# Six PSUM banks instead of eight, and the scans moved ahead of the grid convolution, in one step of a conv / RG-LRU / MoE layer

## The edit

BANKS goes from 8 to 6, so tile n waits for the reader of tile n-6. Seven banks are allocated, since the MoE stage names banks 0 to 6. The tile modT moves from between yb3 and yb4 to before yb0, on TensorE and on ACT (with its copy and its DMA, which ACT now issues ahead of the two loads of x). On DVE, scans(0) moves ahead of conv_rnn(5 to 7), scans(1) ahead of conv_grid(0), scans(2) (and adaC5) ahead of times_gelu(0), and scans(3) ahead of conv_grid(1).

```diff
@@ -61,7 +61,7 @@
-    BANKS = 8
+    BANKS = 6
@@ -142,12 +142,10 @@
-    stream += [("adaC", 11)]
-    add_chunk("yb", 0)
-    stream += [("modT",)]
-    add_chunk("yb", 1)
-    add_chunk("ya", 0)
-    add_chunk("ya", 1)
+    stream += [("adaC", 11), ("modT",)]
+    for kind in ("yb", "ya"):
+        add_chunk(kind, 0)
+        add_chunk(kind, 1)
@@ -237,7 +235,7 @@
-        bank = [ctx.enter_context(nc.psum_tensor(f"bank{i}", [P, 512], F32)) for i in range(BANKS)]
+        bank = [ctx.enter_context(nc.psum_tensor(f"bank{i}", [P, 512], F32)) for i in range(BANKS + 1)]
@@ -825,8 +823,8 @@
             ada_columns(11)
+            transpose_mod()
             project("yb", 0, hs_hl, hs_split)
-            transpose_mod()
             project("yb", 1, hs_hl)
@@ -1226,16 +1224,15 @@
+            ps, free = tile(("modT",))
+            eng.activation(mod_rows, ps[0:2 * 4 * KD, 0:P], ACT.Copy).then_inc(free, 1)
+            wait_read(eng, ("modT",))
+            eng.dma_start(mod_dram[:, :], mod_rows).then_inc(mod_out, 16)
             eng.wait_ge(hs_split, KD)
             rows_of(x_rows[:, 0, :], x_prompt[0], x_again)
             rows_of(x_rows[:, 1:TT, :], x_sample[0].rearrange("(t p) d -> p t d", p=P), x_again)
             for k in range(KD):
                 feed_behind("yb", k)
-                if k == CT - 1:
-                    ps, free = tile(("modT",))
-                    eng.activation(mod_rows, ps[0:2 * 4 * KD, 0:P], ACT.Copy).then_inc(free, 1)
-                    wait_read(eng, ("modT",))
-                    eng.dma_start(mod_dram[:, :], mod_rows).then_inc(mod_out, 16)
@@ -1620,22 +1617,23 @@
             gate_inputs(0)
-            for h in range(4, KD):
+            conv_rnn(4)
+            scans(0)
+            for h in range(5, KD):
                 conv_rnn(h)
-            scans(0)
             gate_inputs(1)
+            scans(1)
             conv_grid(0)
-            scans(1)
             times_b(0)
             ada_columns(4)
             gate_inputs(2)
+            scans(2)
+            ada_columns(5)
             times_gelu(0)
-            ada_columns(5)
-            scans(2)
             ada_columns(6)
             gate_inputs(3)
+            scans(3)
             conv_grid(1)
-            scans(3)
             ada_columns(7)
             times_b(1)
```

## The program it belongs to

```python
mod = (jax.nn.silu(cond) @ p['w_ada'] + p['b_ada'])[:, None, :]
h = rmsnorm(x, p['g_norm1']) * (1 + sc1) + sh1
u = h @ p['w_in']
b_c, c_c, v_c, x_r, g_r, m_a, m_b = jnp.split(u, IN_SPLITS, axis=-1)
y_a = (b_c * conv_over_tokens(c_c * v_c, ...)) @ p['w_conv_out']
x_c = conv_over_tokens(x_r, p['rnn_conv_w'], ...) + p['rnn_conv_b']
#   rg_lru: r, i = sigmoid(x_c @ w_a + b_a), sigmoid(x_c @ w_x + b_x)   (8 heads, 2 directions)
#   log_a = -8 r softplus(-lam); a = exp(log_a); u = sqrt(1 - a^2) * (i * x_c); h = scan(a, u)
y_b = ((h_f + h_b).astype(h.dtype) * jax.nn.gelu(g_r)) @ p['w_rnn_out']
merged = jax.nn.sigmoid(m_a) * y_a + jax.nn.sigmoid(m_b) * y_b
x = x + g1 * (merged @ p['w_o'])
x = x + g2 * hier_moe(rmsnorm(x, p['g_norm2']) * (1 + sc2) + sh2)   # top-1 group, top-2 of 8 experts
```

## Where the time went without the edit

| | |
|---|---|
| median of 3 runs | 1033.16 us (1033.14 to 1033.22) |
| the profiled execution | 1033.22 us, its span 1031.5 us |
| PE busy | 937.8 us (91%), 4226 matmuls |
| DVE busy | 700.5 us (68%) |
| ACT busy | 569.7 us (55%) |
| POOL busy | 285.0 us (28%) |
| DMA | 294.97 MB, mean 286 GB/s |
| chain that ended last | PE 75%, DVE 13%, ACT 4%, issue 3%, SP queue 3%, DMA 2% |

### One profiled run, no edit

One profiled execution on the slowest core, in us unless ns is written; L12 is line 12 of the kernel. 1 busy time (PEld: TensorE's weight loads), 2 busy tenths in 40 slices (PEclk: granted clock), 3 DMA queues, 4 the chain that ended last, 5 costly groups with the idle time before them and its releaser, 6 DMA issues.

```text
span 1031.5 us, 12627 instructions
## 1 busy us (share of the span) xinstructions
PE 937.8 (91%) x4226; PEld 684.4 (66%) x4226; DVE 700.5 (68%) x881; ACT 569.7 (55%) x791; POOL 285.0 (28%) x214
## 2 busy tenths in 40 slices
PE   4499899998999999994899999999999999999980
PEld 2289797888999999444655656656656656566540
DVE  2389696859104442456788888887887888888835
ACT  4366536472334431311777677777767776776723
POOL 0235263635455553301011112112111211121010
PEclk9699899999999999995899999999999999999995
DMA  9992263646462656247589999999999999999804
GB/s 346 304 352 89 82 236 104 232 164 244 165 236 91 223 153 238 102 144 268 180 347 418 410 405 411 409 401 410 402 412 413 400 418 404 411 422 416 370 24 184
DMA packets 69162, 294.97 MB, mean 286 GB/s; under 512 B 8548, under 2 KB 19076, under 8 KB 56836
## 3 DMA queue, kind: packets, MB, share of 16 engines
q1 hardware_dynamic: 62740, 284.40, 71.5%
q0 software_dynamic: 5120, 6.31, 1.9%
q10 hardware_dynamic: 1264, 3.76, 1.0%
HBM read 290.20 MB, written 14.72 MB: 296 GB/s over the span
## 4 chain that ended last, share of the span: by engine, by line
PE 75%; DVE 13%; ACT 4%; issue 3%; SPq 3%; DMA 2%; POOL 0%; POOLq 0%; DVEq 0%; ACTq 0%
PE bank L936 21%; PE bank L919 13%; PE bank L920 12%; PE bank L796 7%; PE bank L798 6%; PE bank L797 6%; PE bank L845 3%; PE bank L909 2%; SPq L520 2%; DVE xcy L1504 2%; DVE lru L1558 1%; SPq L553 1%; ACT lru L1123 1%; DVE cp L1587 1%; DVE cp L1584 1%
## 5 line engine op out<-in xcount | busy, mean ns | idle before, releaser
L457 POOL TENSOR_TENSOR subs<-ring,subs 128x1024 fp32r<-128x1024 f32 x72 | 183.9, 2561 | 217.6 <-ACT subs L1046 217.6
L936 PE MATMUL bank<-ring,zT_buf 128*128 128x512 f32 x496 | 219.2, 595 | 0.0
L796 PE MATMUL bank<-h_hl,subs 128*128 128x384 f32 x512 | 177.7, 347 | 23.3 <-DVE h_hl L1482 14.7
L797 PE MATMUL bank<-h_hl,subs 128*128 128x384 f32 x512 | 175.0, 342 | 0.0
L798 PE MATMUL bank<-h_hl,subs 128*128 128x384 f32 x512 | 174.7, 341 | 0.0
L919 PE MATMUL bank<-subs,x_stack 128*128 128x512 f32 x384 | 162.5, 423 | 3.0 <-ACT x_stack L1310 1.7
L936 PEld LDWEIGHTS bank<-ring,zT_buf 128*128 128x128 f32 x496 | 91.9, 190 | 103.9 <-issue 103.8
L920 PE MATMUL bank<-subs,x_stack 128*128 128x512 f32 x384 | 154.1, 401 | 0.0
L513 DVE TENSOR_TENSOR subs<-ring,subs 128x1024 fp32r<-128x1024 f32 x96 | 112.2, 1222 | 25.5 <-ACT subs L1294 25.5
L796 PEld LDWEIGHTS bank<-h_hl,subs 128*128 128x128 f32 x512 | 98.0, 191 | 32.2 <-issue 18.2
L1046 ACT ACTIVATE subs<-ring 128x1024 fp32r<-128x1024 f32 x72 | 75.8, 1059 | 74.0 <-PE bank L798 66.6
(11 more groups left out here) (220 smaller groups left out, 1461.0 us busy)
## 6 DMA issues: line engine op xcount, KB each, us to landing
ring<-in_w SPq DMA_DIRECT2D x64, 2048.0 KB, 12.4
slot<-in_w SPq DMA_DIRECT2D x16, 2048.0 KB, 16.8
gate_w<-in_w SPq DMA_DIRECT2D x16, 2048.0 KB, 17.1
ring<-in_w_in SPq DMA_DIRECT2D x14, 2048.0 KB, 8.1
ring<-in_w_ada SPq DMA_DIRECT2D x12, 2048.0 KB, 20.0
ring<-in_w_rnn_out SPq DMA_DIRECT2D x2, 2048.0 KB, 7.8
ring<-in_w_conv_out SPq DMA_DIRECT2D x2, 2048.0 KB
ring<-in_w_o SPq DMA_DIRECT2D x2, 2048.0 KB, 7.9
```

What stands on the lines that cost most here:

```text
L457: eng.tensor_tensor(pair[:, 1], src, pair[:, 0].bitcast(F32), ALU.subtract).then_inc(done, 1)
L796: eng.matmul(ps[:, 0:T], pair[:, 1, k, :], x[:, 0, k, :], start=(k == 0), stop=False)
L797: eng.matmul(ps[:, 0:T], pair[:, 0, k, :], x[:, 1, k, :], start=False, stop=False)
L936: mm = eng.matmul(bank[4 + half][:, :], zT_buf[:, j * HALF:j * HALF + P], w[:, j, half * 512:(half + 1) * 512], start=(j == 0), stop=(j == ...
```

## A guess before measuring

PE, nearly full in both stages, was taken as the bound, passing first-stage delays on one for one. Terms -7.4 -2.4 -4.9 +9.8 +9.2 +5.2 +11.8 +6.4 = +27.7 on 1033.2 gave 1061 us; eight-in-ten range 1041 to 1070.

## On the chip

The edit cost 2.4% of the run time.

The change takes **1058.17 us** in the median (1056.67 to 1060.23, 4 runs), the kernel before 1033.19 (4 runs beside it): a ratio of 1.0239, 95% interval 1.0219 to 1.026. The forecast was 1061. The profiled execution has a span of 1056.8 us against 1031.5, so it is 25.3 us that have to be found; the sum made it 27.7. In what follows the lines of the change are those of before less 3 on DVE (L1575 is the L1578 of before) and less 2 on TensorE, ACT and POOL.

A forecast was written before the change was run, and what follows sets the result against it.

The forecast's parts named there:

- the three of before: PE's old first-stage waits, ahead of v0, at batch 2's third gate and at g4, all go: -7.4, -2.4, -4.9 us.
- c2: Near 100 us, PE waits 7.0 us for c2's weights from POOL and loses 2.8 by the clock: +9.8.
- b1: Near 147 us, PE waits 6.4 us for v0's bank, read behind scans(1), and loses 2.8 by the clock: +9.2.
- c5: Near 200 us, PE waits 3.5 us for c5's weights, held behind scans(2), and loses 1.7 by the clock: +5.2.
- b4: Near 246 us, PE waits 9.0 us for v4's bank, read behind scans(3), and loses 2.8 by the clock: +11.8.
- modT: Ahead of yb0, PE waits for DVE's read of adaC11 and transposes: 4.2 us, clock about 2.2: +6.4.
- The clock: Low PE clock after long waits: adds 2.8 us to waits above 4.5 us, 1.7 to those near 3.
- A: Rival, chance 0.18: banks cost nothing, scans run nearly undisturbed; b1 and b4 terms fall to 0 and 2: 1042 us.
- C: Rival, chance 0.12: much slower, all scans at 15.2 or 13.0 us, clock loss 2.8 each time: 1070 to 1075 us.
- B: Rival, chance 0.05: faster, the old waits go and the new stay short, if scans(0) took nothing: 1027 us.
- D: Rival, chance 0.03: no change, as the delays are made up later where PE waits for something else.
- The lock: DVE and POOL exclude each other for whole instructions: three POOL instructions add full length, making 14.5 us beside scans(1).

## Looking back

### Why the prediction came out as it did

The place and the releaser of all five waits stood as forecast, their length within 1 us, and the three of before went as forecast. The sizes, in the order of its parts (forecast, then measured):

- **c2** waits 7.0, 6.9. ACT's copy of xr7 began at 102.8 for a forecast of 103.1.
- **b1** waits 6.4, 7.3. Scans(1) took 15.3 where the prediction took 14: it counted three POOL instructions, and a fourth started at 146.46, inside the scans. The scans began at 136.7 for a forecast of 138.3, and PE was ready for b1 at 145.3 for 146.6, so that v0 was read only 0.5 us earlier than forecast and PE waited 0.9 longer. conv_grid(0) took 9.2, its lower bound, since POOL fell silent.
- **c5** waits 3.5, 3.1. Scans(2) took 9.2 for 8.9.
- **b4** waits 9.0, 8.0: the term that was most off in length. Scans(3) took 13.1, not 14, with three POOL instructions beside it. The prediction misread the rows that would have told three from four. In the kernel before, four POOL instructions fell into the 15.2 us of scans(2) (the last of three that ran to 191.92, and those from 193.15, 197.31 and 201.47), not "three of them back to back at its start", and three into the 13.1 of scans(1).
- **modT** waits 4.2, 3.9.
- **The clock** is the step that was wrong in kind. The rule "2.8 us for a wait above 4.5, 1.7 for one near 3" came from two waits. The five new ones lost 1.8, 2.7, 2.9, 1.5 and 1.9 us for waits of 6.9, 7.3, 3.1, 8.0 and 3.9: the dearest stands behind the shortest, the cheapest behind the longest. The forecast sum for it was 12.3, measured 10.8. Nor does the price belong to the tile: it changes from one execution to the next. The first window is behind the 6.9 us ahead of c2 with eight banks, the second behind the 4.55 us ahead of v0 in the run that only moves adaC7. But for the number of banks, both kernels are the same up to there as those of the windows 106.85:112.50 above and 118.60:124.50 of the earlier trace rows, where 23 and 18 matmuls ran:

```profile
107.27:112.92 5.65, 5.65 (x18) 0.50 0.36 105
118.38:124.28 5.90, 5.90 (x26) 0.76 0.01 3
```

So the same wait cost 1.8 us and then at least 2.6, the other 2.8 and then 1.5. Over the traces of all runs c2's 6.9 us cost 1.5 to 2.9 (eight traces) and c5's 3.1 us 1.4 to 2.9 (seven). The 1.5 us between the forecast sum and the measured one lie within this spread.

With waits of 30.1 forecast and 29.2 measured, the 2.4 us between 27.7 and 25.3 are 0.9 of waits and 1.5 of clock. PE's lateness at adaR4, adaR6 and adaR8 was 0.8, 8.2 and 15.0 us where the sum had +2.4, +9.2 and +14.4.

**The rivals.** A said that the scans run nearly undisturbed; at 15.3 and 13.1 us they did not. Its price was also wrong: with POOL's part cut for v0 to b7, the change gave 1032, not 1042. That run takes the wait in front of c5 away too, which A had kept. The 1050 us with eight banks show that the number of banks is only part of it. C had all scans at 13 to 15; scans(0) and scans(2) took 9.0 and 9.2, as forecast. B fell with the 6.9 us in front of c2, D with the MoE window, which gives nothing back.

**What the sum did not say.** It priced each wait by itself, and that was good enough for the whole. It does not hold for the parts. Undone alone, scans(1) brings 2 to 3 us of its 9.2, scans(3) about 2 of 11.8 (which the expectation written before that run had seen), while scans(0) brings 3 for its 2.4, scans(2) 5 to 6 for its 5.2 and modT 7 for its 6.4. Where the wait is the last link of a chain that goes on (DVE's reads of v, then of b, then the gates), undoing it hands the wait to the next tile. Where a wait hangs on something that nobody else is late for (a gelu, modT), the term is the gain. The first steps of the reasoning also called the waits "bank waits". They are, but the bank only decides at which tile PE meets a late reader.

**The lock.** The rows of scans(1) show one long DVE instruction for each POOL instruction, and 7.3 us where POOL's are cut short. The price is 2.0 us for each, less than the 2.4 to 2.8 that one of them lasts. The prediction's estimate by full lengths gave 14.5 for three; three took 13.1. The Trainium skill (SBUF — State Buffer, "Who interferes with whom") adds that a tensor_tensor contends where both inputs lie in SBUF; by it a read of a bank would not be held up. The trace agrees. These are rows of the kernel before, DVE and then the POOL instruction beside it:

```profile
144.25 0.42 DVE L1584 TENSOR_SCALAR cp<-cp,pT 128x388 f32<-128x388 f32 x1
...
145.90 0.28 DVE L1577 TENSOR_TENSOR cp<-bank,cp 128x128 f32<-128x128 f32 x1
146.10 0.41 DVE L1578 TENSOR_TENSOR cp<-bank,cp 128x256 f32<-128x256 f32 x1
146.55 1.92 DVE L1584 TENSOR_SCALAR cp<-cp,pT 128x388 f32<-128x388 f32 x1
...
145.59 2.65 POOL L457 TENSOR_TENSOR subs<-ring,subs 128x1024 fp32r<-128x1024 f32 x1 [2.33 <-ACT subs L1046]
```

The two that read a bank keep their 0.28 and 0.41 us; the one behind them, from SBUF to SBUF, takes 1.92 us, where the same line took 0.42 at 144.25 with no POOL instruction beside it. That one is a TENSOR_SCALAR, so not only DVE's tensor_tensor and scan are held up.

**Still open.** Why the price of the clock varies between 1.4 and 2.9 us behind the same wait: the traces show that it does, from execution to execution, and not why.

### What to carry to other kernels

A wait that ends on a buffer names the tile at which a late reader is met, not what makes it late. Ask what the reader did before, and whether undoing the wait hands it to the next tile; price a reordering on the whole chain, and an undo of one step by its own run. Where DVE and GpSimd both work from SBUF, count GpSimd's instructions that will fall into a block of DVE's work (here 2.0 us each) before moving the block: the same scans took 7.3 to 17.6 us. Compare the waits of two traces only with another trace of the same code in hand. And two waits of 3 to 5 us, each ended by a reader that stood behind work it did not need, were worth about 4 us each by moving one call past another.

### What was not expected of the hardware

- The same twelve instructions of a scans batch took 7.3 us with POOL's part cut short, 8.9 to 9.2 beside one POOL instruction, 13.1 beside three, 15.2 to 15.3 beside four and 17.6 beside five; each POOL instruction, itself 2.4 to 2.8 us long, costs DVE about 2.0.
- The loss by the low clock did not grow with the wait before it (2.9 us behind 3.1 us of waiting, 1.5 behind 8.0), and behind the same wait of the same code it differed between executions: 1.5 to 2.9 us behind c2's 6.9.
- A wait of PE speeds DVE up, since POOL then has no weights to split: conv_grid(0) took 9.2 us right behind a wait of 7.3 us, and 19.4 where PE had not waited just before.
